# A two-layer decoder trunk with mixture-of-experts: each expert matrix in one transfer, one signal and one wait per first product

## The chip, the cores and the metric

The kernel runs on one core of one Trainium2 chip. The metric is the device time of one execution in microseconds (us), as the median of several runs. All numbers here are in float32.

## What is computed

The trunk has two layers. Each has a mixer (layer 0 attention beside a recurrence, layer 1 gated linear attention), a cross-attention, and a mixture of experts; a final norm follows. The change touches only the mixture of experts. The reference, cut to it:

```python
D_MODEL, SEQ, DEPTH = 1024, 512, 2
MOE_EXPERTS, MOE_TOPK, MOE_FF = 32, 2, 512

# hf: the 512 normed tokens; every token goes to 2 of the 32 experts of its layer
def expert_block(args):
    xe, e = args
    return (jax.nn.silu(xe @ w1[e]) * (xe @ w3[e])) @ w2[e]      # w1, w3: 1024 x 512; w2: 512 x 1024

yb = lax.map(expert_block, (xb, block_e))                         # blocks of rows, sorted by expert
y = jnp.zeros((T, D)).at[buf_tok].add(yb * buf_w[:, None])        # back to the tokens, times the gate
```

Each matrix of an expert has 2 MB, so an expert has 6 MB and the 32 experts of a layer some 200 MB, all of which are read.

## The kernel before

The experts of a layer run in pairs of blocks. Pair i has block 0 (expert 2i for the first 32 blocks) and block 1 (expert 2i+1); each holds up to 64 rows. With these inputs a layer runs 16 pairs, i = 0 to 15. Six buffers of 2 MB hold the weights: w1, w3 and w2 for block 0, and the same for block 1 (`EXPERT = (3, 0)` gives the first buffer of either). There is no second set: a matrix of the next pair can be asked for when the product that reads its buffer is done. Expert 2 (block 0 of pair 1) is the exception: its w1 and w3 go to other memory (`extra_matrix`, L429), so block 0's own buffers take expert 4 early.

**TensorE** (L1793 to L1870) does for pair i, in this order: the first product of block 0 (`up(0, i)`, 16 matmuls over w1 and w3), the second product of block 1 of the pair before (`down(1, i - 1)`), the transpose of block 0's hidden rows, `up(1, i)` with the adding of the pair before's outputs between its matmuls (`add_some`), the transpose of block 1's hidden rows, and `down(0, i)` with the transposes of the next pair's rows in its middle. After the last pair comes `down(1, 15)`.

**The queue of SyncE (SP)** issues the weights (L432 to L476). Ahead of the loop: `up(0, 2)`, `up(1, 1)`, `down(0, 1)`, `down(1, 1)`, `up(1, 2)`, `down(0, 2)`. In the loop, for i from 3: `up(0, i)`, `down(1, i - 1)`, `up(1, i)`, `down(0, i)`. Here `up` stands for the transfers of w1 and w3, `down` for that of w2. SP issues them strictly in this order, each when its wait is met: `y_done` (second product done) for `down`; for `up` two waits, `hh_half` (the first half of the first product has read its four slices of k) before the first halves of w1 and w3, and `hh_done` before the second halves. So the w1 and w3 of an expert come as four transfers of 1 MB, and w2 as one of 2 MB.

On TensorE `up` waits for the first halves (`wa_in`), runs k = 0 to 3, signals `hh_half`, waits for the second halves (`w13_in`), runs k = 4 to 7 and signals `hh_done`.

GpSimd gathers the rows of a pair (`xg<-hrows`) over its own queue. The rows of a layer are stored over ScalarE's queue (`hrows<-hk`) before its experts start.

Of the kernel before, what the change touches and what calls it, by code (L numbers as in the profile page):

```python
# [23 lines left out]
P = 128  # L24
# [25 lines left out]
EXPERT = (3, 0)  # L50
# [102 lines left out]
def trunk(nc, a, hrows, out):  # L153
    with ExitStack() as ctx:
# [18 lines left out]
        W8 = [w[:, :].rearrange("p (k n) -> p k n", k=8) for w in W]  # L173
# [42 lines left out]
        sp = sb("sp", [P, 8, 2 * P], at=S3 + 16 * KB)  # L216
# [92 lines left out]
        def tab(name, shape, dt=F32):  # L309
# [55 lines left out]
            "g_added", "g_state", "g_half", "g_out",  # L365
            "mem_in", "mem_turned", "gup_in",

            "hh_half", "wr_in", "mx_in", "mx_sq", "mx_added", "mx_sum", "mx_root", "mx_rs", "logit_done", "lt_in",
            "plan_v", "plan_a", "plan_p", "plan_g", "slot_hot", "rows_made", "rows_in", "slots_in", "h_turned", "h_taken", "h_stored", "extra_in",
            "xg_turned", "xgT_in", "hh_done", "hs_in", "hs_turned", "sl_in", "act_in", "y_done", "y_in", "y_half",  # L370
            "xg_in", "spread_in", "added", "add_in", "gb_step", "go",
            "fin_in", "f_summed", "f_taken", "out_stored")}
        w_loaded = [ctx.enter_context(nc.semaphore(f"w_loaded{i}")) for i in range(3)]
        x_in = [ctx.enter_context(nc.semaphore(f"x_in{t}")) for t in range(TT)]
        wa_in, w13_in, w2_in = ([ctx.enter_context(nc.semaphore(f"{n}{b}")) for b in range(2)] for n in ("wa_in", "w13_in", "w2_in"))
        block = ctx.enter_context(nc.Block())


# [1 line left out]
        def _(sp):  # L380
# [32 lines left out]
                        src = src.rearrange("(k p) n -> p k n", p=P)  # L413
                    sp.dma_start(dst, src).then_inc(w_loaded[slot], 16)

            def up_half(L, b, e, half):
                k4 = slice(4 * half, 4 * half + 4)
                w1, w3 = (a[k][L][e][0].rearrange("(p k) n -> p k n", p=P) for k in ("moe_w1", "moe_w3"))
                sp.dma_start(W8[EXPERT[b]][:, k4, :], w1[:, k4, :]).then_inc((wa_in, w13_in)[half][b], 16)  # L419
                sp.dma_start(W8[EXPERT[b] + 1][:, k4, :], w3[:, k4, :]).then_inc((wa_in, w13_in)[half][b], 16)  # L420

            def up_weights(L, b, e):
                up_half(L, b, e, 0)
                up_half(L, b, e, 1)

            def down_weights(L, b, e):
                sp.dma_start(W4[EXPERT[b] + 2], a["moe_w2"][L][e][0].rearrange("(p k) n -> p k n", p=P)).then_inc(w2_in[b], 16)
# [4 lines left out]
            def experts(L, pairs):  # L432
                def expert(b, i):
                    e = sp.value_load(bei[0:1, bass.ds(i * 2 + b, 1)], min_val=0, max_val=NX - 1)
                    return bass.ds(e, 1)

                def up(b, i, readers=0):

                    e = expert(b, i)
                    sp.wait_ge(s["hh_half"], (i - readers) * 2 + (pairs * 2 + (b + L + 1)))  # L440
                    if readers:
                        sp.sem_inc(wa_in[b], 32)
                    up_half(L, b, e, 0)
                    sp.wait_ge(s["hh_done"], (i - readers) * 2 + (pairs * 2 + (b + L + 1)))
                    if readers:
                        sp.sem_inc(w13_in[b], 32)
                    up_half(L, b, e, 1)

                def down(b, i):
                    e = expert(b, i)  # L450
                    sp.wait_ge(s["y_done"], i * 2 + (pairs * 2 + (b + L + 1)))
                    down_weights(L, b, e)

                sp.wait_ge(s["res_done"], 16 * (L + 1))
                up_weights(L, 1, slice(1, 2))
                down_weights(L, 1, slice(1, 2))
                sp.wait_ge(s["h_turned"], TT * (L + 1))
                extra_matrix(HT, a["moe_w1"][L][EXTRA:EXTRA + 1][0])
                sp.wait_ge(s["rows_made"], 4 * L + 2)
                sp.wait_ge(s["h_stored"], 16 * TT * (L + 1))  # L460
                extra_matrix(WX, a["moe_w3"][L][EXTRA:EXTRA + 1][0])
                sp.wait_ge(s["plan_v"], PLAN_V * (L + 1))
                trips = sp.value_load(nit[0:1, 0:1], min_val=MIN_TRIPS, max_val=MAX_TRIPS)
                up(0, 2, readers=1)
                up(1, 1)
                down(0, 1)
                down(1, 1)
                up(1, 2)
                down(0, 2)
                with sp.Fori(3, trips) as i:  # L470
                    up(0, i)
                    down(1, i - 1)
                    up(1, i)
                    down(0, i)
                down(1, trips - 1)
                return trips  # L476
# [610 lines left out]
        def _(pe):  # L1087
# [4 lines left out]
                return te.matmul(o, l, r, start=first, stop=last)  # L1092


            for name, first in (("hh_done", 1), ("hh_half", 1), ("y_done", 1), ("xg_turned", 1), ("added", 4)):
                pe.sem_inc(s[name], first)
            pe.wait_ge(s["consts"], 1)
            pe.wait_ge(s["gain_in"], 16)
# [612 lines left out]
            def moe(L, pairs):  # L1711
# [61 lines left out]
                    ins.then_inc(s["plan_p"], 1)  # L1773

                pe.sem_inc(s["hh_done"], 1)
                pe.sem_inc(s["hh_half"], 1)
                pe.sem_inc(s["y_done"], 1)

                def turn_rows(arrived):
# [13 lines left out]
                def up(b, i, between=None, extra=False):  # L1793
# [3 lines left out]
                    if extra:  # L1797
                        pe.wait_ge(s["extra_in"], 32 * (L + 1))
                    else:
                        pe.wait_ge(wa_in[b], (i + 1) * 32 + pairs * 32)  # L1800
                    for k in range(KD):
                        if k == 4:
                            ins.then_inc(s["hh_half"], 1)
                        if between and k in (2, 4, 6):
                            between(k)
                        if k == 4 and not extra:
                            pe.wait_ge(w13_in[b], (i + 1) * 32 + pairs * 32)
                        x = xgT[:, b, k, :]
                        mm(ps[0:64, 2 + b, :], x, first[:, k, :], k == 0, k == KD - 1)
                        ins = mm(ps[64:128, 2 + b, :], x, third[:, k, :], k == 0, k == KD - 1)  # L1810
# [645 lines left out]
```

## Time and profile before

| | us |
|---|---|
| median of 3 runs | 1855.28 (1853.74 to 1870.42) |
| the profiled execution | 1862.81 |
| its span, first to last instruction | 1861.0 |
| TensorE busy | 1754.9 (94%) |
| VectorE, ScalarE, GpSimd busy | 539.8, 524.4, 169.5 |
| moved by DMA | 466.40 MB, mean 251 GB/s |

The profile has one execution. Its page gives busy time by engine, the span in 40 equal slices (46.5 us each), and the chain of work that ended last, followed back from the end. The trace also gives instructions in order of time, busy times of a stretch with the DMA engines' share, packets and bytes of each DMA queue in a stretch, and for a DMA issue the time until it landed. A matmul here is float32 and stands as two or more records (`x2`), so a first product is `x32`. PE is TensorE, SPq is SyncE's queue.

### The profile page before, as it was taken

The numbers are of one execution on the slowest core, as the hardware profiler recorded it, in microseconds if no ns is written. First come the engines' busy times: TensorE is split into PE (matmuls) and PEld (weight loads), VectorE is DVE, ScalarE is ACT, GpSimd is POOL, SyncE is SP. The second block draws the span as 40 slices with busy tenths as digits, with TensorE's granted clock in tenths as the row PEclk, the third lists the DMA queues.
The fourth block names the chain that finished last, engine by engine and source line by source line (L and its number), as shares of the span: only waits on it lengthen the run. The fifth ranks groups of instructions, "written<-read, shape, count | busy, mean of one in ns | idle before, by whom it ended". The sixth has DMA issues, their size and how long they took to land.

```text
span 1861.0 us, 23577 instructions
## 1 busy us (share of the span) xinstructions
PE 1754.9 (94%) x9202; PEld 844.7 (45%) x9202; DVE 539.8 (29%) x973; ACT 524.4 (28%) x934; POOL 169.5 (9%) x208
## 2 busy tenths in 40 slices
PE   8999899999999989898999999999999998989898
PEld 4555777455433333333334443686443333333333
DVE  2154555322332313131313004212242231313133
ACT  3244342243422221212123004423332222121213
POOL 2000351020100000000001000221100000000000
PEclk9999799999999999999999999999999999999999
DMA  7210100160399999999994113104099999999995
GB/s 193 91 46 1 47 2 2 68 255 20 130 391 422 423 422 423 424 423 421 418 390 173 47 45 133 48 1 184 0 375 424 423 423 422 423 424 423 423 421 201
DMA packets 88564, 466.40 MB, mean 251 GB/s; under 512 B 22319, under 2 KB 24479, under 8 KB 48058
## 3 DMA queue, kind: packets, MB, share of 16 engines
q1 hardware_dynamic: 77600, 450.98, 59.8%
q0 software_dynamic: 4608, 7.92, 1.2%
q10 hardware_dynamic: 6298, 6.68, 1.1%
q8 instruction: 43, 0.70, 0.2%
q14 instruction: 15, 0.12, 0.0%
HBM read 468.12 MB, written 6.29 MB: 255 GB/s over the span
## 4 chain that ended last, share of the span: by engine, by line
PE 57%; DMA 35%; DVE 4%; ACT 2%; SPq 1%; issue 1%; POOL 0%; ACTq 0%; DVEq 0%; POOLq 0%
PE ps L1092 52%; DMA W<-in_moe_w 33%; PE ps L1301 2%; DMA hrows<-hk 2%; SPq L419 1%; ACT hk L1015 0%; DVE CS L1987 0%; PE ps L1782 0%; PE ps L1819 0%; DVE XI L2120 0%; POOL sqo L600 0%; DMA xin<-in_x 0%; PE ps L1530 0%; PE ps L1238 0%; DVE XJ L2056 0%
## 5 line engine op out<-in xcount | busy, mean ns | idle before, releaser
L1092 PE MATMUL ps<-W,xgT 128*64 128x512 f32 x1984 | 458.2, 599 | 24.4 <-DMA W<-in_moe_w 22.9
L1092 PE MATMUL ps<-HT,W 128*128 128x512 f32 (+2 forms) x896 | 337.4, 533 | 4.3 <-DVE HT L1952 1.4
L1092 PE MATMUL ps<-W,act 128*64 128x512 f32 x1024 | 240.0, 601 | 33.4 <-DMA W<-in_moe_w 33.4
L1092 PEld LDWEIGHTS ps<-W,xgT 128*64 128x64 f32 x1984 | 131.2, 136 | 273.3 <-issue 235.7
L1092 PEld LDWEIGHTS ps<-HT,W 128*128 128x128 f32 (+1 forms) x896 | 166.3, 188 | 163.1 <-issue 151.0
L1048 ACT ACTIVATE ysb<-ps 32x512 f32<-32x512 f32 x248 | 146.0, 589 | 267.2 <-PE ps L1092 265.0
L2381 DVE TENSOR_TENSOR XT<-ps,XT 128x512 f32<-128x512 f32 x248 | 159.6, 685 | 182.8 <-PE ps L1092 182.8
L2375 DVE TENSOR_TENSOR act<-ps,sl 128x256 f32<-128x256 f32 x64 | 26.9, 420 | 473.8 <-ACT sl L1041 473.8
L1037 ACT ACTIVATE hs<-ps 128x512 f32<-128x512 f32 x64 | 38.2, 597 | 441.5 <-PE ps L1092 441.5
L1092 PE MATMUL ps<-spread,ysb 64*128 64x256 f32 x992 | 140.4, 402 | 3.2 <-DVE ysb L2401 1.7
L1092 PEld LDWEIGHTS ps<-W,act 128*64 128x64 f32 x1024 | 65.9, 136 | 160.4 <-issue 107.9
L1092 PEld LDWEIGHTS ps<-spread,ysb 64*128 64x128 f32 x992 | 85.6, 186 | 108.0 <-DVE XT L2381 49.6
L633 POOL COPY idc<-idx 128x1 int32 (+1 forms) x32 | 5.8, 182 | 862.7 <-PE ps L1782 804.7
L1092 PE MATMUL ps<-W,HT 128*128 128x512 f32 (+1 forms) x192 | 63.2, 488 | 0.0
L1092 PE MATMUL ps<-xo,W 128*128 128x512 f32 x128 | 56.3, 595 | 0.0
L1092 PE MATMUL ps<-XC,W 128*128 128x512 f32 x128 | 56.1, 592 | 0.0
L2371 DVE COPY xgT<-ps 128x1024 f32<-128x1024 f32 x32 | 39.2, 1224 | 51.5 <-PE ps L1782 51.5
L1933 DVE TENSOR_TENSOR XT<-ps,XT 128x512 f32<-128x512 f32 (+1 forms) x32 | 20.0, 624 | 115.1 <-PE ps L1092 115.1
L1092 PEld LDWEIGHTS ps<-W,HT 128*128 128x128 f32 x192 | 31.4, 191 | 32.2 <-issue 32.2
L1819 PEld LDWEIGHTS ps<-ident,hs 128*128 128x128 f32 x256 | 26.8, 140 | 40.6 <-issue 24.3
L1819 PE MATMUL ps<-ident,hs 128*128 128x128 f32 x256 | 42.0, 287 | 2.8 <-ACT hs L1037 2.8
L1782 PEld LDWEIGHTS ps<-ident,xg 128*128 128x128 f32 x256 | 27.4, 141 | 27.5 <-issue 24.3
(422 smaller groups left out, 1598.6 us busy)
## 6 DMA issues: line engine op xcount, KB each, us to landing
W<-in_moe_w SPq DMA_DIRECT2D x248, 1024.0 KB, 17.8
W<-in_moe_w SPq DMA_DIRECT2D x64, 2048.0 KB, 23.4
W<-in_od_w_in SPq DMA_DIRECT2D x6, 2048.0 KB, 8.1
W<-in_ev_w_in SPq DMA_DIRECT2D x3, 2048.0 KB, 7.8
W<-in_xa_wq SPq DMA_DIRECT2D x2, 2048.0 KB, 8.5
W<-in_xa_wo SPq DMA_DIRECT2D x2, 2048.0 KB, 11.9
hrows<-hk ACTq DMA_DIRECT2D x8, 512.0 KB, 15.8
HT<-in_moe_w SPq DMA_DIRECT2D x2, 2048.0 KB, 16.9
```

The lines of the kernel that those rows point to most:

```text
L419: sp.dma_start(W8[EXPERT[b]][:, k4, :], w1[:, k4, :]).then_inc((wa_in, w13_in)[half][b], 16)
L633: g.tensor_copy(idc[:, :], column).then_inc(s["gb_step"], 1)
L1037: sc.activation(hs[b][:, :].rearrange("p (k q) -> p k q", k=4), ps[:, 2 + b, :].rearrange("p (q k) -> p k q", k=4), ACT.Copy).then_inc(s[" ...
L1048: ins = sc.activation(ysb[o:o + HB, 512 * h:512 * h + 512], ps[r:r + HB, 6, :], ACT.Copy)
L1092: return te.matmul(o, l, r, start=first, stop=last)
L1301: return te.matmul(o, l, r, start=first, stop=False, skip_group_check=True)
L1782: ins = te.transpose(ps[:, k // 4, P * (k % 4):P * (k % 4) + P], xg[:, k * P:k * P + P], ident[:, :])
L1819: ins = te.transpose(ps[:, 4, f * P:f * P + P], hs[b][:, f * P:f * P + P], ident[:, :])
L1933: ve.tensor_tensor(XT[:, mt, cols], ps[:, at + mt % 2, cols], XT[:, mt, cols], ALU.add).then_inc(s["xt_ready"], 1)
L2371: ve.tensor_copy(by_rows(xgT), ps[:, 0:2, :].rearrange("p w (g b c) -> p (w g) b c", g=8, b=2)).then_inc(s["xgT_in"], 1)
L2375: ve.tensor_tensor(act_[b][:, :, :], ps[:, 4, :].rearrange("p (f c) -> p f c", f=4)[:, :, BLK:2 * BLK], sl[b][:, :, :], ALU.mult).then_inc ...
L2381: return ve.tensor_tensor(x, ps[:, SUM_BANKS[m % 2][h], :].rearrange("p (k t q) -> p k t q", k=2, t=2), x, ALU.add)
```

## The change

An expert's w1 and w3 come in one transfer each, 2 MB, instead of two halves each. The semaphores `hh_half` and `wa_in` are gone. SP's `up` waits once, for `hh_done`, and issues both matrices; TensorE's `up` waits once, ahead of k = 0, for both matrices, and signals once, after k = 7.

```diff
-            def up_half(L, b, e, half):
-                k4 = slice(4 * half, 4 * half + 4)
-                w1, w3 = (a[k][L][e][0].rearrange("(p k) n -> p k n", p=P) for k in ("moe_w1", "moe_w3"))
-                sp.dma_start(W8[EXPERT[b]][:, k4, :], w1[:, k4, :]).then_inc((wa_in, w13_in)[half][b], 16)
-                sp.dma_start(W8[EXPERT[b] + 1][:, k4, :], w3[:, k4, :]).then_inc((wa_in, w13_in)[half][b], 16)
-
             def up_weights(L, b, e):
-                up_half(L, b, e, 0)
-                up_half(L, b, e, 1)
+                for m, name in enumerate(("moe_w1", "moe_w3")):
+                    sp.dma_start(W8[EXPERT[b] + m], a[name][L][e][0].rearrange("(p k) n -> p k n", p=P)).then_inc(w13_in[b], 16)
...
                     e = expert(b, i)
-                    sp.wait_ge(s["hh_half"], (i - readers) * 2 + (pairs * 2 + (b + L + 1)))
-                    if readers:
-                        sp.sem_inc(wa_in[b], 32)
-                    up_half(L, b, e, 0)
                     sp.wait_ge(s["hh_done"], (i - readers) * 2 + (pairs * 2 + (b + L + 1)))
                     if readers:
                         sp.sem_inc(w13_in[b], 32)
-                    up_half(L, b, e, 1)
+                    up_weights(L, b, e)
...
                     else:
-                        pe.wait_ge(wa_in[b], (i + 1) * 32 + pairs * 32)
+                        pe.wait_ge(w13_in[b], (i + 1) * 32 + pairs * 32)
                     for k in range(KD):
-                        if k == 4:
-                            ins.then_inc(s["hh_half"], 1)
                         if between and k in (2, 4, 6):
                             between(k)
-                        if k == 4 and not extra:
-                            pe.wait_ge(w13_in[b], (i + 1) * 32 + pairs * 32)
```

## Rows read from the trace of the kernel before

**Rows 1.** The page: busy us, share of the span, instructions of each engine.

```profile
PE 1754.9 (94%) x9202; PEld 844.7 (45%) x9202; DVE 539.8 (29%) x973; ACT 524.4 (28%) x934; POOL 169.5 (9%) x208
```

**Rows 2.** The page: half matrices issued, count, KB each, us to landing.

```profile
W<-in_moe_w SPq DMA_DIRECT2D x248, 1024.0 KB, 17.8
```

**Rows 3.** Windows: stretch, length, busy us by engine, PEclk, DMA share, GB/s.

```profile
640.00:950.00 310.00, 282.92 (x1444) 107.27 (x1442) 74.92 (x122) 66.73 (x120) 11.99 (x20) 1.00 1.01 422
...
1490.00:1800.00 310.00, 284.36 (x1454) 108.36 (x1456) 75.89 (x123) 66.95 (x121) 12.00 (x20) 1.00 1.01 423
```

**Rows 4.** The chain that ended last, one pair: start us, us, what.

```profile
700.81 25.49 DMA W<-in_moe_w
...
726.34 4.89 PE ps L1092 x24
...
731.81 25.46 DMA W<-in_moe_w
```

**Rows 5.** Waits of 640 to 950 us: us in total, times, longest.

```profile
PE ps L1092 <- DMA W<-in_moe_w: 27.1, 20, 1.8
```

**Rows 6.** DMA queue of SP, 564 to 569 us: all packets, then its packets, MB, share.

```profile
DMA packets 286, 2.09 MB, mean 418 GB/s; under 512 B 31, under 2 KB 31, under 8 KB 31
...
q1 hardware_dynamic: 286, 2.09, 100.6%
```

**Rows 7.** The same of 554 to 559 us.

```profile
DMA packets 149, 2.17 MB, mean 434 GB/s; under 512 B 16, under 2 KB 16, under 8 KB 16
...
q1 hardware_dynamic: 148, 2.16, 102.4%
```

**Rows 8.** Timeline of SP, layer 0: start us, us, issue.

```profile
538.24 10.63 SPq L427 DMA_DIRECT2D W<-in_moe_w  x2
...
559.90 0.33 SPq L419 DMA_DIRECT2D W<-in_moe_w  x1
...
566.32 0.33 SPq L427 DMA_DIRECT2D W<-in_moe_w  x1
```

**Rows 9.** Timeline of TensorE, layer 0: `up(1, 1)`, then `up(1, 2)` start.

```profile
548.99 1.94 PE L1092 MATMUL ps<-W,xgT 128*64 128x512 f32 x8
...
576.95 1.94 PE L1092 MATMUL ps<-W,xgT 128*64 128x512 f32 x8
```

**Rows 10.** Issues of 538 to 539, 566 to 567, 524 to 525: last number, us to landing.

```profile
W<-in_moe_w SPq DMA_DIRECT2D x1, 2048.0 KB, 20.9
...
W<-in_moe_w SPq DMA_DIRECT2D x1, 2048.0 KB, 15.0
...
WX<-in_moe_w SPq DMA_DIRECT2D x1, 2048.0 KB, 7.6
```

**Rows 11.** Layer 1: issues of 1392 to 1393 and of 1420.5 to 1421.5.

```profile
W<-in_moe_w SPq DMA_DIRECT2D x1, 2048.0 KB, 21.0
...
W<-in_moe_w SPq DMA_DIRECT2D x1, 2048.0 KB, 13.5
```

**Rows 12.** Layer 1, timeline of SP and of TensorE around `up(1, 1)`.

```profile
1392.51 10.64 SPq L427 DMA_DIRECT2D W<-in_moe_w  x2
...
1420.99 0.34 SPq L427 DMA_DIRECT2D W<-in_moe_w  x1
...
1403.65 1.94 PE L1092 MATMUL ps<-W,xgT 128*64 128x512 f32 x8 [0.45 <-DMA W<-in_moe_w]
```

**Rows 13.** The chain at the last `up(1, 15)` of either layer.

```profile
948.53 24.16 DMA W<-in_moe_w
...
972.73 11.80 PE ps L1092 x64
...
1801.51 24.12 DMA W<-in_moe_w
...
1825.67 11.80 PE ps L1092 x64
```

**Rows 14.** Windows: a stretch at the lower granted clock.

```profile
1363.00:1366.00 3.00, 3.00 (x10) 1.06 (x8) 2.71 (x10) 0.66 (x4) 0.00 (x0) 0.50 1.03 437
```

More of the change, by code:

```diff
@@ L366, in trunk @@
             "mem_in", "mem_turned", "gup_in",
-            "hh_half", "wr_in", "mx_in", "mx_sq", "mx_added", "mx_sum", "mx_root", "mx_rs", "logit_done", "lt_in",
+            "wr_in", "mx_in", "mx_sq", "mx_added", "mx_sum", "mx_root", "mx_rs", "logit_done", "lt_in",
             "plan_v", "plan_a", "plan_p", "plan_g", "slot_hot", "rows_made", "rows_in", "slots_in", "h_turned", "h_taken", "h_stored", "extra_in",
@@ L374, in trunk @@
         x_in = [ctx.enter_context(nc.semaphore(f"x_in{t}")) for t in range(TT)]
-        wa_in, w13_in, w2_in = ([ctx.enter_context(nc.semaphore(f"{n}{b}")) for b in range(2)] for n in ("wa_in", "w13_in", "w2_in"))
+        w13_in, w2_in = ([ctx.enter_context(nc.semaphore(f"{n}{b}")) for b in range(2)] for n in ("w13_in", "w2_in"))
         block = ctx.enter_context(nc.Block())
@@ L1092, in mm @@
                 return te.matmul(o, l, r, start=first, stop=last)
-            for name, first in (("hh_done", 1), ("hh_half", 1), ("y_done", 1), ("xg_turned", 1), ("added", 4)):
+            for name, first in (("hh_done", 1), ("y_done", 1), ("xg_turned", 1), ("added", 4)):
                 pe.sem_inc(s[name], first)
@@ L1775, in moe @@
                 pe.sem_inc(s["hh_done"], 1)
-                pe.sem_inc(s["hh_half"], 1)
                 pe.sem_inc(s["y_done"], 1)
```

## The prediction

> **What bounds the kernel now.** I read the page first. TensorE is busy for 94% of the span [rows 1], which looks like a kernel bound by TensorE. The busy times of the two expert stages say otherwise: over 640 to 950 us and over 1490 to 1800 us the DMA engines' share is 1.01 and they move 422 and 423 GB/s, while TensorE is busy for 282.92 and 284.36 of 310 us [rows 3]. So both are near full, and the chain of waits decides. It goes through the weights: a wait of 25.49 us from an issue to a landing, then 4.89 us of TensorE up to the signal that lets the next first half be asked for, then again 25.46 us of DMA [rows 4]. One pair of blocks takes 731.81 - 700.81 = 31.0 us. A transfer takes 25 us to land because it stands behind some 25 us of other transfers, not because it is slow itself: 2 MB (2.097 million bytes) at 423 GB/s take 4.96 us. TensorE waits for weights in 20 places over ten pairs, 27.1 us together, 2.7 us per pair, none longer than 1.8 us [rows 5]. TensorE alone would need 576.95 - 548.99 = 27.96 us from one `up(1, ...)` to the next, measured where weights lay ready [rows 9]. So in the steady stretch the DMA queue sets 31.0 us per pair, and TensorE has 3 us to spare.
>
> Three places follow in which the change can act: what the queue moves per pair, the time when the queue has nothing to do, and the first and last pair of each layer, where one landing is waited for with nothing else going on.
>
> **Fewer and larger transfers.** 248 halves [rows 2] become 124 whole matrices. What a whole one saves is read from two stretches of 5 us of the same queue. From 564 to 569 us it moved 286 packets, of which 31 are small (under 512 bytes, a transfer's signals) and 255 carry 2.09 MB, 8 KB each, in a share of 100.6% of 16 engines: 5 x 16 x 1.006 = 80.5 us, 0.315 us each [rows 6]. From 554 to 559 us, 148 less 16 small = 132 packets carry 2.16 MB, 16 KB each, in 81.9 us, 0.620 us each [rows 7]. Two of the first cost 0.630, so a packet of 16 KB saves 0.01 us. A matrix has 128 rows of 16 KB, 8 per engine: 8 x 0.01 = 0.08 us per matrix, 0.32 us per pair. That counts only where the queue never runs empty. The bounds: nothing (the difference is within what such short stretches tell apart), and 0.16, twice it. I take 0.08. The issues themselves cost SP 0.33 us each, and SP only waits: nothing.
>
> **The later request.** SP now asks for both matrices at `hh_done`, which comes 559.90 - 548.99 = 10.9 us after the start of `up(1, ...)` [rows 8, 9], where the first halves were asked for after 4.9 us [rows 4]. Behind this wait on SP stands only the `down` of the same block, whose own condition comes later still. In the steady stretch it costs nothing: when both matrices of a block have landed and `up` starts, the queue still holds w2 of block 0, w1 and w3 of block 0, and w2 of block 1, four matrices and one gather, 4 x 4.9 + 1.3 = 20.9 us (the gather from the pair's 31.0 less 6 x 4.94). The request comes after 10.9 us. A transfer asked for in a nearly empty queue landed after 7.6 us [rows 10], 2.7 more than its bytes take; so 20.9 - 10.9 - 2.7 = 7.3 us of cover are left. For block 0, whose `up` has nothing between its matmuls, there is more. TensorE would then wait once per pair, for the rest of 31.0 - 0.3 - 28.0 = 2.7 us, ahead of `up(1, ...)`.
>
> **Where the cover is missing.** At the start of a layer SP issues w2 of pair 1 for both blocks early and then must wait for `up(1, 1)` before it can ask for expert 5. Layer 0: `down(0, 1)` was issued at 538.24 and landed 20.9 us later, at 559.1 [rows 8, 10]; the one behind it ends 4.9 us on, and with 0.3 us saved by the four whole matrices ahead the queue is empty at 563.7. `up(1, 1)` started at 548.99, as its first halves landed [rows 9]. Its second halves stand right behind them, 4.96 us, less 0.3: it now starts at 553.65. The request follows 10.9 us later, at 564.6, after the queue is empty. Both matrices land at 564.6 + 2.7 + 2 x 4.9 + 1.3 (the gather of that time) = 578.4, and w2 behind them at 583.3. Before, that w2 was issued at 566.32 and landed after 15.0, at 581.3 [rows 8, 10]. The queue is 2.0 us late. TensorE needs `up(1, 2)` at 553.65 + 27.96 = 581.6, so it isn't held up itself. The next request, at 592.5, comes before the queue runs out at 583.3 + 3 x 4.9 = 598.0: no second gap. Layer 1 alike: w2 landed at 1392.51 + 21.0 = 1413.5; `up(1, 1)` moves from 1403.65 to 1408.3; request at 1419.2; w2 of the next pair lands at 1419.2 + 2.7 + 3 x 4.9 + 1.3 = 1437.9, before at 1420.99 + 13.5 = 1434.5 [rows 11, 12]. Late by 3.4 us. Bounds of this term: 0 (the request finds something left in the queue) and 5.
>
> From there 52 matrices per layer (13 pairs) are moved in a full queue: 52 x 0.08 = 4.2 us gained per layer.
>
> **The last pair.** `up(1, 15)` started at 972.73 and 1825.67, when its first halves landed, and TensorE's work ran from there to the end of the layer [rows 13]. There is no later pair for which the 25 us of queue could pay. The second halves came 4.96 us after the first and were hidden under k = 0 to 3 and the adding between them. Now they are waited for: 4.96 us per layer. Bounds: 3 and 5.9 (the time from its start to k = 4, since no wait is seen inside).
>
> **The sum.** Layer 0: +2.0 - 4.2 + 5.0 = +2.8. Layer 1: +3.4 - 4.2 + 5.0 = +4.2. Together +7.0 us. The profiled execution took 1862.8 us (span 1861.0), so it would take 1869.8. It stands 7.5 us above the median of the runs, 1855.3; there I forecast 1862.3. That is +0.4%, too little to be told from no change, for which I take 1%.
>
> "DMA: Bandwidth & Descriptors" of the Trainium skill (section "Anatomy of one DMA") gives a transfer a fixed 2.0 us besides its bytes at 436 GB/s, most of it the receipt of the last write. If that were paid for each transfer, 124 fewer would save an estimated 248 us by that page. The measured 423 GB/s over transfers of 1 and 2 MB [rows 3] leave no room for it in a full queue; where a queue was nearly empty the trace does show 2.7 us over the bytes [rows 10], so there it agrees. The forecast goes by the rows.
>
> **The rivals.**
> 1. *The saving wins.* If a whole matrix saves more than the 0.08 us, the forecast turns into a gain. For: the two packet times are from stretches of only 5 us. Against: 422 GB/s is one rate for the whole mix, and packets of 16 KB ran at most at 434 in their stretch. The losses are 2.0 + 3.4 + 9.9 = 15.3 us, the matrices 104, so it decides from 0.147 us per matrix. At 0.16 the time is 1855.3 + 15.3 - 16.6 = 1854; a gain over 1% would need 0.33. 8% for any clear gain below 1850, 3% for over 1%.
> 2. *The queue runs dry in every pair.* For: the request of block 1 comes 6 us later than before and no buffer is spare. Against: 7.3 us of cover. It would need a landing that takes 10 us beyond its bytes. Per us of gap, 13 pairs x 2 layers = 26 us: at 1 us the time is 1888. 10%.
> 3. *TensorE's clock falls.* The waits are gathered: 5 us ahead of `up(1, 1)`, some 4 us ahead of `up(1, 15)`, 2.7 us once per pair where there were two of 1.0 and 1.8. The trace shows one stretch at 0.50 granted, 3 us long, after a time of short matmuls with idle time between [rows 14]; half speed over 3.4 us costs 1.7 us. At the four places that hang on the path it is 4 x 1.7 = 7 us: 1869. Within the steady pairs it is covered by the 2.7 us. 15%.
> 4. *Nothing changes*: saving and losses even out at 1855, within 3 us. 12%.
>
> Rule for 3: "TensorE: Matmul & The Clock Gate" of the Trainium skill (section "HAM oscillation") warns that waits for a DMA between groups of matmuls let the clock fall again. The trace agrees only in part: with 2.7 us of waits per pair the granted clock was 1.00 throughout [rows 3].
>
> **How the numbers follow.** My forecast (losses at both ends of a layer over a small saving, 1858 to 1868) has 52%. Its neighbours 3 and 4, and the milder part of 1, also end within 1%, which is 1836.7 to 1873.8. Slower by over 1% is rival 2 and a tail of 3 with later gaps: 13%. Faster by over 1%: 3%. Same: 84%. The range reaches from saving 0.16 (1854, less the spread of runs, 1852) to rival 3 with a further gap of 3 us per layer (1869 + 6 = 1875).
>
> **What would show it.** In the profile after: the weights as 2 MB issues; a pair in the steady stretch at 30.7 us (31.0 would mean no saving, above it a dry queue and a DMA share under 1); `up(1, 1)` starting some 5 us later after the pair before it; a dip of the DMA share of 2 to 3 us before expert 5's weights; one wait of 2.5 to 3 us per pair instead of two; the last `up(1, 15)` starting 5 us later after the last `down(1, 14)` than now; the granted clock at 1.00 in between. It would be wrong if landings in the steady stretch were late by the shallower queue itself, or if the engines do not finish a transfer together, so that some of them run dry long before the last.

## The result, and the profile after

The changed kernel takes 1873.66 us (median of 20 runs, 1863.66 to 1887.76). The kernel before, run beside it on the same chip, takes 1860.97 us (20 runs, 1852.32 to 1881.45). The ratio is 1.0077, with a 95% interval from 1.0053 to 1.0101. On 1861 us that is 14 us slower, with 10 to 19 in the interval. The forecast was 7 us slower, which is within 1%, as this is. So the sign was right and the size was about half of what came. One term that the sum held at zero, TensorE's clock at the start of a layer, was not zero. The forecast time, 1862.3 us, was reckoned from the first three runs of the kernel before (1855.28). Over 20 runs that kernel stands at 1860.97, so 5.7 of the 11.4 us between forecast and measured time come from there and say nothing of the change.

The profiled execution after took 1872.58 us (span 1870.8 us, mean granted clock 0.982). The one before took 1862.81 us (span 1861.0, mean clock 0.990). That difference, 9.8 us, can be placed. I measure each expert stage from the issue of WX, the first weight transfer of the layer's routed experts ("+0"), to the start of three products of TensorE, all read from the timelines:

| | `up(1, 1)` | `up(1, 2)` | `up(1, 15)` | pair in the steady stretch |
|---|---|---|---|---|
| before, layer 0 / 1 | +24.73 / +24.82 | +52.69 / +52.78 | +448.47 / +446.84 | 30.96 us |
| after, layer 0 / 1 | +29.30 / +29.36 | +58.85 / +58.96 | +453.83 / +452.51 | 30.64 us |
| difference | 4.6 / 4.5 | 6.2 / 6.2 | 5.4 / 5.7 | -0.32 us |

The two stages together are 11.0 us longer. Below I call that sum of both layers, against this profile of before, the **stage difference**. Ahead of the first stage the kernel after was 1.9 us quicker, between the stages 0.7 us slower, and what follows the last `up(1, 15)` is as long as before: 11.0 - 1.9 + 0.7 = 9.8 us.

The page of the kernel after:

```profile
PE 1765.4 (94%) x9202; PEld 853.9 (46%) x9202; DVE 539.7 (29%) x973; ACT 524.8 (28%) x934; POOL 169.6 (9%) x208
...
L1082 PE MATMUL ps<-W,xgT 128*64 128x512 f32 x1984 | 464.0, 605 | 61.3 <-DMA W<-in_moe_w 59.8
...
W<-in_moe_w SPq DMA_DIRECT2D x188, 2048.0 KB, 17.8
```

All weights now come as 2 MB transfers; the halves of [rows 2] are gone. TensorE is busy 10.5 us longer than in [rows 1] with the same 9202 matmuls: the same work was done more slowly. The idle time ahead of the first products is 61.3 us.

Waits of TensorE from 640 to 950 us, after (total, times, longest):

```profile
PE ps L1082 <- DMA W<-in_moe_w: 27.1, 11, 2.7
```

The total is that of [rows 5] to the tenth. The 20 waits have become 11, and the longest is 2.7 us where it was 1.8.

The chain of waits, after, one pair:

```profile
682.27 19.27 DMA W<-in_moe_w
...
701.58 10.76 PE ps L1082 x56
...
712.92 19.24 DMA W<-in_moe_w
...
732.20 10.76 PE ps L1082 x56
```

732.20 - 701.58 = 30.62 us per pair. The chain alternates as in [rows 4], now with one longer step of TensorE (10.76 us, up to `hh_done`) and one shorter step of DMA.

Windows, after (stretch, length, busy us by engine, granted clock, DMA share, GB/s). The first two are the stretches of [rows 3], the next two are the 22 us behind `up(1, 1)` in each layer, the others are details of these:

```profile
640.00:950.00 310.00, 285.17 (x1458) 109.99 (x1460) 75.21 (x122) 66.73 (x120) 12.01 (x20) 0.99 1.00 421
1490.00:1800.00 310.00, 288.06 (x1458) 110.33 (x1456) 74.60 (x120) 66.73 (x120) 12.01 (x20) 0.98 1.00 422
...
552.00:574.00 22.00, 22.00 (x110) 8.76 (x108) 7.04 (x11) 3.33 (x6) 1.20 (x2) 0.92 0.76 308
1412.00:1434.00 22.00, 21.65 (x108) 8.68 (x110) 7.03 (x11) 3.34 (x6) 1.20 (x2) 0.92 0.74 301
...
558.00:559.00 1.00, 1.00 (x10) 0.69 (x8) 0.00 (x0) 0.00 (x0) 0.00 (x0) 1.00 0.81 344
559.00:560.00 1.00, 1.00 (x6) 0.34 (x6) 0.78 (x2) 0.00 (x0) 0.00 (x0) 1.00 0.50 213
560.00:561.00 1.00, 1.00 (x8) 0.18 (x4) 0.51 (x1) 0.00 (x0) 0.00 (x0) 1.00 0.41 172
562.00:564.00 2.00, 2.00 (x12) 0.58 (x10) 1.29 (x2) 0.00 (x0) 0.00 (x0) 1.00 0.00 0
1423.00:1425.00 2.00, 2.00 (x12) 0.61 (x10) 1.19 (x2) 0.23 (x1) 0.00 (x0) 1.00 0.00 0
...
553.00:556.00 3.00, 3.00 (x12) 1.19 (x8) 0.00 (x0) 0.00 (x0) 0.00 (x0) 0.50 1.00 426
1413.00:1416.00 3.00, 3.00 (x10) 0.89 (x8) 0.00 (x0) 0.00 (x0) 0.00 (x0) 0.52 1.01 431
```

The kernel before, 22 us at the same distance from the issue of WX:

```profile
554.00:576.00 22.00, 22.00 (x116) 8.52 (x114) 5.74 (x9) 3.93 (x7) 1.20 (x2) 1.00 1.00 420
1408.00:1430.00 22.00, 22.00 (x116) 8.59 (x114) 5.74 (x9) 3.94 (x7) 1.20 (x2) 1.00 1.01 422
```

Three things are to be seen. In the steady stretch the DMA share is still 1.00: the queue is full. Behind `up(1, 1)` it is 0.76 and 0.74, so 22 x 0.24 = 5.3 us and 22 x 0.26 = 5.7 us of queue time are lost (I call this the **dip**); from 561 to 565 us in layer 0 and from 1422 to 1425 us in layer 1 nothing moves at all. Before, it was 1.00. And ahead of the dip, as `up(1, 1)` starts, TensorE runs at 0.50 of its clock, 1.2 GHz, in both layers. Before, it ran at 1.00 there.

Timeline of TensorE, after (start, length, instructions, idle time before them):

```profile
551.65 2.46 PE L1082 MATMUL ps<-W,xgT 128*64 128x512 f32 x8 [3.20 <-DMA W<-in_moe_w]
554.04 2.08 PE L1082 MATMUL ps<-spread,ysb 64*128 64x256 f32 x8
...
581.20 1.94 PE L1082 MATMUL ps<-W,xgT 128*64 128x512 f32 x8
...
1412.35 2.99 PE L1082 MATMUL ps<-W,xgT 128*64 128x512 f32 x8 [3.31 <-DMA W<-in_moe_w]
```

In [rows 9] the first eight matmuls of `up(1, 1)` took 1.94 us, here 2.46 and 2.99. From `up(1, 1)` to `up(1, 2)` it is 581.20 - 551.65 = 29.55 us (29.60 in layer 1) in place of 27.96: 1.6 us more in each layer, with no wait in between.

### The profile page after: what moved, and what is told of

Read it like the earlier page. It is cut to its first block, busy times and chain, and to the rows that moved or that the text cites. A ratio compares the mean times of both kernels' runs of the same rounds, so it can differ in the third digit from the quotient of the medians.

```text
span 1870.8 us, 23274 instructions
## 1 busy us (share of the span) xinstructions
PE 1765.4 (94%) x9202; PEld 853.9 (46%) x9202; DVE 539.7 (29%) x973; ACT 524.8 (28%) x934; POOL 169.6 (9%) x208
## 4 chain that ended last, share of the span: by engine, by line
PE 67%; DMA 27%; DVE 4%; ACT 1%; issue 1%; SPq 1%; POOL 0%; DVEq 0%; ACTq 0%; POOLq 0%
PE ps L1082 62%; DMA W<-in_moe_w 26%; PE ps L1291 2%; SPq L418 1%; DVE CS L1972 0%; DVE XI L2105 0%; PE ps L1804 0%; POOL sqo L590 0%; PE ps L1520 0%; PE ps L1771 0%; PE ps L1228 0%; DVE XJ L2041 0%; PE ps L1095 0%; PE ps L1724 0%; DVE KKt L2076 0%
## 5 line engine op out<-in xcount | busy, mean ns | idle before, releaser
L1082 PE MATMUL ps<-W,xgT 128*64 128x512 f32 x1984 | 464.0, 605 | 61.3 <-DMA W<-in_moe_w 59.8
```

## The experiments

My theory after the comparison: a whole matrix saves 0.08 us; the gathered wait costs 5 us at the end of a layer and delays its start; there it also lets the clock fall, which together with the later request drains the queue. The rivals: the later request does the damage alone; the steady pairs lose too; whole transfers themselves are slower; or the difference is the clock of TensorE all over the kernel.

**One wait, and nothing else.** The kernel before, waiting for both halves at once; transfers and requests as before.

```diff
                         pe.wait_ge(wa_in[b], (i + 1) * 32 + pairs * 32)
+                        pe.wait_ge(w13_in[b], (i + 1) * 32 + pairs * 32)
...
-                        if k == 4 and not extra:
-                            pe.wait_ge(w13_in[b], (i + 1) * 32 + pairs * 32)
```

> The kernel before with one thing changed: TensorE waits for both halves of w1 and w3 ahead of k = 0 (transfers of 1 MB and their early requests as before). Theory (the change loses where a layer's first and last pair wait for one landing): up(1, 1) and up(1, 15) start 5.0 us later in either layer; the first is paid back by the queue, which stays full (request of expert 5 at 559, queue empty at 564), the second is not: +5.0 us per layer, +10 us in all, and a steady pair stays at 31.0 us. Rival (the later request is what costs): 0 us. Rival (TensorE's clock falls in the longer waits): above +10 us, up to +14, with stretches at 0.5 granted clock right after the waits.

Measured: 1.0062 [1.0022, 1.0103], stage difference +17.3 us (6.5 and 10.8), where 10 were expected. `up(1, 1)` starts 5.4 and 5.0 us later, `up(1, 15)` 6.5 and 10.8. The steady pair is 30.94 us as before. TensorE's timeline in one of the pairs of the steady stretch, the clock there, and the 22 us behind `up(1, 1)` in each layer:

```profile
736.36 3.68 PE L1092 MATMUL ps<-W,xgT 128*64 128x512 f32 x8 [2.91 <-DMA W<-in_moe_w]
739.97 2.08 PE L1092 MATMUL ps<-spread,ysb 64*128 64x256 f32 x8
```
```profile
736.00:740.00 4.00, 3.64 (x10) 0.88 (x10) 0.16 (x1) 0.00 (x0) 0.00 (x0) 0.50 0.99 416
...
558.00:580.00 22.00, 21.89 (x108) 8.63 (x110) 7.03 (x11) 3.34 (x6) 1.20 (x2) 0.92 0.93 365
1418.00:1440.00 22.00, 21.05 (x98) 8.47 (x100) 7.04 (x11) 2.00 (x4) 1.20 (x2) 0.84 0.89 351
```

The gathered wait alone makes the kernel slower, and more so than 5 us per layer. It also lets the clock fall: here a single wait of 2.91 us is followed by eight matmuls that take 3.68 us in place of 1.94. Not every such wait does it: behind those of 2.92, 2.95, 2.89 and 2.90 us in the same run the eight took 1.94. In a steady pair the fall hides in the wait of the next pair. The queue did not stay full as I had expected: behind `up(1, 1)` 1.5 and 2.4 us of its time are lost (shares 0.93 and 0.89). Of what the second layer lost beyond the first (4.3 us), a part goes with that and with a longer fall of the clock, since from `up(1, 1)` to `up(1, 2)` layer 1 took 30.80 us and layer 0 29.55. The rest I have not placed.

**The later request alone.** The kernel before, both halves asked for at `hh_done`.

```diff
-                    sp.wait_ge(s["hh_half"], ...)
-                    if readers:
-                        sp.sem_inc(wa_in[b], 32)
-                    up_half(L, b, e, 0)
                     sp.wait_ge(s["hh_done"], ...)
                     if readers:
+                        sp.sem_inc(wa_in[b], 32)
                         sp.sem_inc(w13_in[b], 32)
+                    up_half(L, b, e, 0)
                     up_half(L, b, e, 1)
```

> The kernel before with one thing changed: SP asks for the first halves of w1 and w3 only at hh_done, together with the second halves (1 MB transfers and TensorE's two waits as before). Theory (25 us of queue cover it): up(1, 1) starts as before, its hh_done comes at 559.9, the queue is empty at 564, so no gap; within 2 us of before, a steady pair at 31.0 us. Rival (the queue runs dry in each pair, since requests come 3.4 and 5.9 us later): over +10 us and a steady pair above 31.3 us.

Measured: 0.999 [0.9953, 1.0028], stage difference -0.05 us, pair 30.95 us. Its waits and its windows (the steady stretch, then the 22 us behind `up(1, 1)`):

```profile
PE ps L1090 <- DMA W<-in_moe_w: 26.9, 20, 1.7
```
```profile
640.00:950.00 310.00, 283.15 (x1444) 107.26 (x1442) 75.21 (x122) 66.63 (x120) 11.97 (x20) 1.00 1.01 420
...
551.00:573.00 22.00, 22.00 (x116) 8.71 (x116) 5.75 (x9) 3.93 (x7) 1.20 (x2) 1.00 1.00 410
```

No dip, two waits per pair as in [rows 5]. The later request costs nothing as long as `up(1, 1)` starts on time. The later request does no damage alone.

**The change, with its transfers in halves.** One wait and one request as after, but 1 MB transfers; the counts on `w13_in` are doubled to match.

```diff
-                for m, name in enumerate(("moe_w1", "moe_w3")):
-                    sp.dma_start(W8[EXPERT[b] + m], ...).then_inc(w13_in[b], 16)
+                for k4 in (slice(0, 4), slice(4, 8)):
+                    for m, name in enumerate(("moe_w1", "moe_w3")):
+                        sp.dma_start(W8[EXPERT[b] + m][:, k4, :], ...[:, k4, :]).then_inc(w13_in[b], 16)
```

> The changed kernel with the transfers cut again into halves of 1 MB (four at hh_done, one wait): it differs from the changed kernel in the size of the transfers alone. Theory (a whole matrix saves 0.08 us in a full queue): a steady pair takes 31.0 us in place of 30.64, so 104 x 0.08 = 8 us more than the changed kernel, +22 us against before. Rival (the size of a transfer is nothing): the same time as the changed kernel, +14 us against before, a pair at 30.64.

Measured: 1.0108 [1.0065, 1.015], stage difference +21.4 us, pair 30.94 us. Behind `up(1, 1)`:

```profile
555.00:577.00 22.00, 21.59 (x108) 8.45 (x110) 7.04 (x11) 3.34 (x6) 1.20 (x2) 0.92 0.74 297
1421.00:1443.00 22.00, 21.78 (x106) 8.63 (x108) 7.04 (x11) 3.34 (x6) 1.20 (x2) 0.90 0.72 293
```

The pair is back at its old length: whole matrices are worth 30.94 - 30.64 = 0.30 us per pair, 0.08 per matrix. The stages are 10.4 us longer than after; 104 matrices at 0.08 make 8.3 of it, and the dips (5.7 and 6.2 us) another 0.9. So whole transfers are the good part of the change. Against the kernel with one wait, which differs in asking early, the stages are 4.1 us longer (3.7 of it in layer 0), and the dips are 5.7 and 6.2 us in place of 1.5 and 2.4: the later request, free by itself, costs once `up(1, 1)` starts late.

**Halves again at the two ends: `up(1, 1)` and the last `up(1, 15)`.** The rest as after. The last pair is taken out of the loop for this. The cut shows SP's part; TensorE's waits are split to match.

```diff
-                up(1, 1)
+                up(1, 1, split=True)
...
-                with sp.Fori(3, trips) as i:
+                with sp.Fori(3, last) as i:
...
+                up(0, last)
+                down(1, last - 1)
+                up(1, last, split=True)
+                down(0, last)
```

> The changed kernel with only up(1, 1) and up(1, 15) of either layer in halves and two waits; everything else whole. Theory (loss only at the ends, gain in between): up(1, 1) and up(1, 15) start on their first halves again, expert 5 is asked for at 560 before the queue is empty, so both losses go and 116 matrices save 0.08 us each: -9 us against before (0.995), a steady pair at 30.64 us, no stretch at 0.5 granted clock at up(1, 1). Rival (something else costs, such as single waits within the pairs or the clock in them): at or above before.

Measured: 0.9991 [0.9937, 1.0046], stage difference +2.0 us, where -9 were expected. TensorE's timeline in layer 0 (the first line is the turning of the rows that the gather brings for the first pair; the others are the last two `up(1, ...)`), then its waits and the clock in the steady stretch:

```profile
535.24 1.54 PE L1786 MATMUL ps<-ident,xg 128*128 128x128 f32 x8 [4.55 <-DMA xg<-hrows,idc]
...
943.69 1.94 PE L1097 MATMUL ps<-W,xgT 128*64 128x512 f32 x8 [2.66 <-DMA W<-in_moe_w]
...
971.65 1.94 PE L1097 MATMUL ps<-W,xgT 128*64 128x512 f32 x8
```
```profile
PE ps L1097 <- DMA W<-in_moe_w: 26.6, 10, 2.8
```
```profile
640.00:950.00 310.00, 283.42 (x1458) 109.12 (x1456) 76.07 (x123) 66.73 (x120) 12.02 (x20) 1.00 1.00 422
```

The stages win back 9 of the 11 us. But the last `up(1, 15)` starts with no wait ahead of it, 27.96 us after `up(1, 14)`: that is TensorE's own pace [rows 9]. Its first halves lay ready, yet TensorE had started `up(1, 14)` late, when its whole weights were in. So halving only the last pair wins 29.45 - 27.96 = 1.5 us of the 5. The start in layer 0 shows something else: TensorE waited 4.55 us for the gather, where it had waited 1.4 before. And in the steady stretch it waited once per pair, for up to 2.8 us, and the clock stayed at 1.00 (in layer 1 too): a single wait of that length can be followed by a fall, and need not be.

**Filling the waits.** After, with matmuls on data at hand added ahead of each `up(1, ...)`: 5 pairs of them at the first, 2 at each other. Their product is overwritten.

```diff
+                        for _ in range(fill):
+                            mm(ps[0:64, 2 + b, :], xgT[:, b, 0, :], HT[:, 0, :])
+                            mm(ps[64:128, 2 + b, :], xgT[:, b, 0, :], WX[:, 0, :])
...
-                        up(1, i, between=lambda k: add_some(i, k))
+                        up(1, i, between=lambda k: add_some(i, k), fill=5 if extra else 2)
```

> The changed kernel with matmuls of no use put ahead of the one wait of each up(1, i): five pairs of them (4.4 us) at up(1, 1), two (1.8 us) at the others, into the bank that the product then overwrites. They fit into the wait (3.2 us at up(1, 1) in the changed kernel's profile, after the clock's fall included some 5; 2.6 us in a steady pair). Theory (half of the loss is TensorE's clock, which falls in the gathered waits): no stretch at 0.5 granted clock at up(1, 1) in either layer, its hh_done comes 1.6 us sooner and so does expert 5's request; the mean granted clock over the runs rises from 0.978 towards that of the kernel before (0.986), and the time falls by 4 to 8 us against the changed kernel, to +2 to +5 us against before. Rival (the clock's stretches have nothing to do with these waits): clock 0.978 and the time of the changed kernel.

Measured: 1.0037 [1.0002, 1.0072], stage difference +12.4 us, pair 30.65 us; the mean clock over its runs is 0.990, that of the kernel before 0.986. Its waits and the steady stretch:

```profile
PE ps L1082 <- DMA W<-in_moe_w: 4.7, 6, 1.0
```
```profile
640.00:950.00 310.00, 305.24 (x1558) 115.75 (x1556) 75.16 (x122) 69.37 (x125) 11.97 (x20) 1.00 1.00 423
```

The filling covers most of the waits; with it the clock stays up, and the steady pair does not get shorter: there the falls of the clock are hidden behind the queue. `up(1, 1)` began 3.1 and 1.0 us later than after, which covers what the clock gave: five pairs of fillings were too many, and in layer 0 TensorE also came to them 2.0 us later (28.06 us after the issue of WX, where its wait began at 26.10 in the profile after). In layer 1 it came as early (25.98 and 26.05 us), so that unfilled the wait would have been as long as after. The clock stayed at 1.00, and from `up(1, 1)` to `up(1, 2)` it is 29.68 us, of which 1.77 are the next fillings: 27.91 in place of 29.60. In total time this run is inconclusive.

**Halves for block 1 everywhere, whole matrices for block 0.**

```diff
+                for sem, k4 in ((w13_in[1], slice(0, 4)), (wb_in, slice(4, 8))) if b else ((w13_in[0], slice(0, 8)),):
...
+                        if k == 4 and b:
+                            pe.wait_ge(wb_in, (i + 1) * 32 + pairs * 32)
```

> The changed kernel with the matrices of block 1 in halves and with two waits, those of block 0 whole with one; all asked for at hh_done. Theory: up(1, 1) and up(1, 15) start on first halves as before, no late request, and the halves of block 0 save 0.16 us per pair (a pair at 30.8 us): from the WX request to the start of up(1, 15) 446 and 445 us in the two layers (448.5 and 446.8 before, 453.8 and 452.5 changed), clock as before, -3 to -5 us against before. Rival (the transfer size slows the gather at the start by more than is saved): not faster than before.

Measured: 1.0022 [0.998, 1.0064], stage difference +1.7 us, where -3 to -5 were expected; pair 30.78 us in layer 0: half of the saving is kept, `up(1, 1)` starts 2.9 and 2.6 us late, and the last `up(1, 15)` on time in layer 0 and 1.8 us late in layer 1. In layer 1 pairs of 32.4 and of 29.2 us alternate. Their mean, 30.8, is the queue's pace again.

**Halves at the start and in the last two pairs.** The kernel of the ends split, with `up(1, 14)` in halves too.

```diff
+                up(0, last + 1)
+                down(1, last)
+                up(1, last + 1, split=True)
+                down(0, last + 1)
```

> The changed kernel with up(1, 1) and the last two up(1, i) of either layer in halves with two waits. In the run that split only the last one, up(1, 15) waited for nothing and started 27.96 us after up(1, 14), which had started on whole matrices: TensorE itself was 5 us behind the queue in every pair. Theory: with up(1, 14) on its halves too, up(1, 15) starts 2 to 3.4 us sooner than there, 448 and 444 us after the WX request; -3 to -6 us against before. Rival (TensorE's lag comes from elsewhere): as with only the last one split, 450 and 447 us.

Measured: 0.9987 [0.9946, 1.0028], stage difference -4.2 us. The last two pairs take 27.96 and 28.50 us. This confirms the reading of the end: `up(1, 15)` gets back its early start only if `up(1, 14)` had one. By its ratio this kernel can't be told from the one before.

**After, once more**, the kernel unchanged, beside the last three:

> The changed kernel once more, beside the other three on the same chip. Both theories: 1.0 to 1.3% slower than before by the mean, mean granted clock near 0.978, and in the profile a stretch at 0.5 granted clock that begins within 2 us of the start of up(1, 1) in either layer. Rival (those stretches fell there by chance in the first profile): none there.

Measured: 1.0047 [1.0003, 1.0091], an interval that overlaps with the first one; stage difference +9.1 us (5.4 and 3.7). Its two first `up(1, 1)`, layer 0 and layer 1:

```profile
543.72 3.52 PE L1082 MATMUL ps<-W,xgT 128*64 128x512 f32 x8 [3.37 <-DMA W<-in_moe_w]
...
1404.26 1.94 PE L1082 MATMUL ps<-W,xgT 128*64 128x512 f32 x8 [1.75 <-DMA W<-in_moe_w]
```

Chance made an experiment here. In layer 1 TensorE had waited 3.09 us for the gather already and reached `up(1, 1)` later, so its wait for the weights was 1.75 us in place of 3.37. The clock had fallen behind the gather (0.50 from 1387 to 1389 us), where the wait for the weights covered it, and was up again at `up(1, 1)`: `up(1, 2)` came 27.96 us later in place of 29.6, and against before this layer lost 3.7 us where the other lost 5.4.

**And halves for `up(0, 2)` as well**, the transfers ahead of which the first gather runs:

```diff
-                up(0, 2, readers=1)
+                up(0, 2, readers=1, split=True)
```

> The kernel that split up(1, 1) and the last two up(1, i), and in addition the matrices of up(0, 2) in halves of 1 MB (they stand in SP's queue while the first gather of the layer runs in GpSimd's). Theory (the gather shares the engines packet by packet, so beside packets of 16 KB it takes longer): the first gather lands after 9 to 10 us in place of 12.5, TensorE waits for it 1.4 us in place of 3 to 4.6, up(1, 1) starts 24.7 to 25 us after the WX request (28.1 and 26.0 before this edit), up(1, 15) 443.5 and 444 us after it (448.5 and 446.8 in the kernel before); -5 to -9 us against before, the fastest of all. Rival (the gather's time is chance): up(1, 1) still at 28 and 26 us and no gain over the kernel without the edit.

Measured: 0.9961 [0.992, 1.0003], stage difference -3.9 us. Behind `up(1, 1)`:

```profile
567.00:589.00 22.00, 22.00 (x114) 8.50 (x116) 7.04 (x11) 3.93 (x7) 1.20 (x2) 1.00 0.96 397
1422.00:1444.00 22.00, 22.00 (x116) 8.45 (x114) 6.07 (x10) 3.93 (x7) 1.20 (x2) 1.00 0.99 407
```

The dip is 0.9 and 0.2 us, where it was 2.2 and 0.7 without this edit, and TensorE waited 1.8 and 1.2 us for the gather in place of 3.2 and 2.6. But `up(1, 15)`, expected 443.5 and 444 us after the issue of WX, came at 446.3 and 445.2, and the stage difference is no better than without the edit (-3.9 and -4.2 us). By its ratio this is the fastest of all kernels run, 7 us faster than before; the interval just reaches no change and overlaps with that of the kernel without the edit. A gain from these halves, or from all of them against the kernel before, is not shown in total time.

**Halves at the start only.**

```diff
-                up(1, 1)
+                up(1, 1, split=True)
```

> The changed kernel with only up(1, 1) of either layer in halves with two waits; the last pairs as changed. Theory (the start of a layer costs through the late request for expert 5 and the clock's fall in the wait, the end costs 5 us of its own): no dry queue and no low clock at up(1, 1), so that up(1, 15) starts 1.5 to 3 us sooner after the WX request than changed (453.8, 452.5): 451 and 449 us; its last pair takes 29.5 us as changed. Rival (all of the loss is in the end): 453.8 and 452.5 again.

One run: 1869.55 us, stage difference +5.5 us. Behind `up(1, 1)`, and the first rows of the gather in layer 0:

```profile
554.00:576.00 22.00, 21.97 (x118) 8.75 (x116) 7.46 (x12) 4.29 (x8) 1.20 (x2) 1.00 0.91 372
1412.00:1434.00 22.00, 22.00 (x118) 8.92 (x120) 7.46 (x12) 3.62 (x7) 1.20 (x2) 1.00 0.91 372
```
```profile
537.24 1.51 PE L1781 MATMUL ps<-ident,xg 128*128 128x128 f32 x8 [2.67 <-DMA xg<-hrows,idc]
```

The dip is 2.0 us in each layer, where it was 5.3 and 5.7. The stages are 5.5 us shorter than after. A wait of 2.67 us for the gather was followed by slow matmuls too: eight that take 1.09 us otherwise took 1.51.

**The start filled, nothing else.** After, with 3 pairs of matmuls on data at hand ahead of `up(1, 1)` alone; their product is overwritten.

```diff
+                        up(1, i, between=lambda k: add_some(i, k), fill=3 if extra else 0)
```

> The changed kernel with matmuls of no use only ahead of up(1, 1), three pairs of them (2.6 us) in a wait of 3.2 and 3.3 us; they are sized to end before the weights land, where the five pairs of the earlier run ended 3.0 and 1.0 us after. Theory (the clock's fall in this wait costs 1.6 us of the path per layer): up(1, 1) starts 29.3 to 29.4 us after the WX request as changed, no stretch at 0.5 granted clock begins there, up(1, 2) follows after 27.96 to 28.1 us in place of 29.55 to 29.6, and the last pair starts 452 and 451 us after the request in place of 453.8 and 452.5. Rival (the slower first matmuls of up(1, 1) come from something else than the wait): 29.6 us again.

One run: 1872.35 us, stage difference +8.1 us (3.5 and 4.6). TensorE's timeline and the windows behind `up(1, 1)`:

```profile
553.60 1.89 PE L1082 MATMUL ps<-W,xgT 128*64 128x512 f32 x8
...
581.51 1.94 PE L1082 MATMUL ps<-W,xgT 128*64 128x512 f32 x8
```
```profile
553.00:575.00 22.00, 22.00 (x118) 8.76 (x116) 7.46 (x12) 3.65 (x7) 1.20 (x2) 1.00 0.80 325
1413.00:1435.00 22.00, 22.00 (x118) 8.74 (x116) 7.46 (x12) 3.95 (x8) 1.20 (x2) 1.00 0.79 319
```

The granted clock is 1.00, and from `up(1, 1)` to `up(1, 2)` it is 581.51 - 553.60 = 27.91 us. `up(1, 1)` began 0.9 and 0.7 us later than after, and still the stages are 1.8 and 1.1 us shorter; the dips are 4.4 and 4.6 us. So the fall of the clock at this one place costs 1.8 to 2.8 us per layer (what the stages gained and the later start together), and the queue passes it on. The later start has two parts. TensorE had waited longer for the gather (2.37 and 3.58 us) and came to the fillings 27.6 and 27.5 us after the issue of WX, not at 26.1 as after, and the fillings then ended past the landing. Without them the wait would have been some 1.7 to 1.9 us, by the start of `up(1, 1)` after, and behind 1.75 us the clock had stood in the repeat. So this run shows what the start is worth without the fall. That a filling can keep the clock up is shown by layer 1 of the run with all waits filled. The whole time of this single run did not fall with the stages: 1872.35 is that of the profile after. Its gain shows in the stages alone.

**Before, once more**, beside it:

> The kernel before once more, for a second profile of it. All theories: up(1, 1) 24.7 to 24.9 us and up(1, 15) 446.5 to 448.5 us after the WX request in either layer, pairs of 31.0 us; whatever differs more than that between two profiles of the same kernel can't be read as an effect of an edit.

One run: 1864.27 us, stage difference -0.2 us, pair 30.95 us. So the stages of the kernel before repeat within 0.2 us, those of the kernel after within 2 (11.0 and 9.1), and these 2 us go with the fall of the clock that was missing once.

## Why the prediction was wrong in its size

**What held.** The saving: predicted 31.0 to 30.7 us per pair and 0.08 us per matrix, measured 30.96 to 30.64 and 0.08. The start: `up(1, 1)` 4.66 us later, measured 4.6 and 4.5. The steady stretch: one wait of 2.7 us per pair, DMA share 1.00 to 421 and 422 GB/s, no dry queue (rival 2 did not come). The place of the dip, ahead of expert 5's weights. The later request costs nothing by itself. Rivals 1 and 4, that the saving wins or that it evens out, are out.

**The step that failed: the clock, which the sum held at zero.** It was only rival 3, with 15% and 1.7 us at each of four places. It came at two of the four, `up(1, 1)` of both layers, with 1.6 us each. At the last `up(1, 15)` it did not: in layer 0 the wait there was 1.42 us and the eight matmuls behind it took 1.94 us. I had argued from [rows 3] that waits of 2.7 us per pair leave the clock at 1.00. But these were two waits of 1.0 and 1.8 us, and the change gathers them: the rows of before could not speak for the wait after. The run with one wait shows that the gathering lets it fall. In all seven starts with an unfilled wait of 3.2 us or more (after, its repeat, one wait, after in halves) the first eight matmuls of `up(1, 1)` were slow, at 2.46 to 3.68 us; in the four filled starts they took 1.89. The filled starts and the repeat of after show what it costs: without the fall the way from `up(1, 1)` to `up(1, 2)` is 27.91 and 27.96 us.

With 1.6 us added, the steps of the prediction meet the stages to within 1.0 us. In the run with the start filled nothing is to be added but its later start:

| | predicted, layer 0 / 1 | with the clock or the later start | measured |
|---|---|---|---|
| after | +2.8 / +4.2 | +1.6 / +1.6: 4.4 / 5.8 | 5.4 / 5.7 |
| after again | +2.8 / +4.2 | +1.6 / 0: 4.4 / 4.2 | 5.4 / 3.7 |
| start filled | +2.8 / +4.2 | +0.9 / +0.7: 3.7 / 4.9 | 3.5 / 4.6 |

For the kernel after that is 7.0 + 3.2 = 10.2 us against 11.0 measured.

**The dip** was 5.3 and 5.7 us and not the 2 to 3 I had named as a sign. 1.6 us of it is the request made late by the clock. Another part costs less than it looks: the share of the DMA engines fell in steps of 0.81, 0.50 and 0.41 before nothing moved, which is 0.19 + 0.50 + 0.59 = 1.3 us of engines that were through earlier than the last one. My working went by landings, so by the last engine; that this is the one which the next landing waits for is my reading, and no run tests it.

"TensorE: Matmul & The Clock Gate" of the Trainium skill (section "HAM oscillation") tells of a kernel in which waits of some 3 to 5 us for a DMA between groups of matmuls brought the clock down each time. The traces here agree at the starts of the layers: waits of 3.20, 3.31 and 3.37 us were followed by slow matmuls, one of 1.75 was not. They go further on the short side, and are less regular there: behind 2.91 us in the kernel with one wait the clock was at 0.50 as well, and behind four waits of 2.89 to 2.95 us in the same run it was not.

The fixed 2.0 us that the prediction takes from "DMA: Bandwidth & Descriptors" of the Trainium skill (section "Anatomy of one DMA") are a fit for transfers that GpSimd issues, and the 2.7 us of [rows 10] are of SP's queue, so the two agree in size only. Nothing in the sum rests on it.

**The last pair.** 5 us was the right size, but the reason was only half told. It is not `up(1, 15)` alone that waits for its second halves: TensorE has started each `up(1, ...)` before it 5 us behind the landing of what would have been its first halves, and with 27.96 us of work per pair it cannot catch up in one. The runs with one and with two pairs in halves show that.

**What stays open.** The stage difference is 11.0 and 9.1 us in two profiles; the ratios say 14 (10 to 19) and 9 (1 to 17). They agree within their intervals. The mean granted clock over the runs of a kernel is 0.975 to 0.980 where both matrices are waited for at once throughout (one wait, after in halves, after, after again), and 0.986 and 0.988 for before and the late request. Whether falls that come with the change, but outside the places named, add a few microseconds to the median is not settled: the steady pairs hide theirs, and no experiment edits the rest of the kernel. That rival 3 gave +14 us, as the first ratio does, is no proof of it, since two of its four places stayed at full clock. Open too is most of what the second layer lost beyond the first in the kernel with one wait.

What the profiles do show is where most of the scatter of whole times lies. TensorE takes up the choice of layer 0's experts, ahead of any expert product, at 506.8 us in the kernel before, 505.9 after, 497.1 in the repeat of after and 521.9 with the last two pairs in halves. These 25 us are more than any difference treated here, and they go with the clock long before the experts. The first two lines are of the kernel before, the third of the repeat of after, the last of the run with the last two pairs in halves:

```profile
200.00:300.00 100.00, 93.54 (x1512) 82.30 (x1512) 54.92 (x117) 37.20 (x81) 40.27 (x36) 0.89 0.01 2
300.00:400.00 100.00, 96.96 (x586) 55.47 (x587) 37.66 (x55) 36.35 (x55) 16.12 (x16) 0.97 0.22 75
...
200.00:300.00 100.00, 91.60 (x1622) 78.67 (x1621) 59.82 (x127) 38.63 (x85) 42.32 (x37) 1.00 0.01 2
...
300.00:400.00 100.00, 96.87 (x556) 58.26 (x553) 33.09 (x50) 27.02 (x42) 9.91 (x12) 0.80 0.15 51
```

So the profiled executions of the two kernels with the shortest stages took 1873.02 and 1875.26 us in all. A few microseconds in the stages are read from the stages, and the median of a dozen runs hardly resolves them.

## What to carry to other kernels

A wait per half of a weight is worth nothing in the middle of a stream that the queue bounds, and all of its landing time at the two ends, where no queue stands behind it: make the transfers large in the middle and keep them split for the first pair and the last two. Here that brought the stages to 4 us under those of the kernel before, and no gain over it that the ratios can tell. When a change gathers short waits into a long one, look not at their sum but at the longest, at what the clock does behind it, and at which request then comes too late for a queue that has nothing else to do.

## What the runs showed of the hardware that I had not expected

- Whether the clock falls is not settled by the idle time in total, nor by the length of one wait alone. As 20 waits of up to 1.8 us, 27 us of waits in ten pairs left the granted clock at 1.00. As single waits of up to 2.8 us they left it at 0.99 and 0.98 after, at 0.97 in the repeat, and at 1.00 with the ends split. Where it fell behind a wait that bounded nothing, it cost nothing (pair 30.64 us with falls, 30.65 us with the waits filled).
- The landing of the first pair's gather moves about by microseconds, also between profiles of one kernel. In two profiles of each kernel TensorE waited for it up to 2.1 us before (in one layer not at all) and 0.7 to 3.1 us after, up to 4.55 us with whole matrices and halves mixed, and 1.2 and 1.8 us with halves around it. In one run the longer wait for it, and so the shorter one for the weights, went with a clock that did not fall at `up(1, 1)`.
- A full queue that empties does so over two to three microseconds and not at one moment: shares of 0.81, 0.50 and 0.41 in layer 0 before nothing moved, and of 0.42, 0.50 and 0.04 in layer 1.
